# The first projection of a fused two-block transformer: raw rows turned at once, the root of the norm on the outputs, first loads in chunks, zero products ahead

**Profile.** How to read it: one execution, slowest core, us unless ns; L and a number is a source line. 1 busy time by engine, 2 the same in 40 slices (tenths; PEclk the granted TensorE clock), 3 DMA queues, 4 the chain that set the end, 5 groups by cost and what they waited for, 6 DMA issues and landing times.

```text
span 1094.2 us, 14036 instructions
## 1 busy us (share of the span) xinstructions
PE 1078.3 (99%) x5856; PEld 928.6 (85%) x5856; DVE 726.8 (66%) x782; ACT 523.3 (48%) x593; POOL 59.0 (5%) x109
## 2 busy tenths in 40 slices
PE   6999999999999999999999999999999999999998
PEld 4989898898888888998888888888888887888886
DVE  4666575567878676675656877868757388574654
ACT  5655555354444445334445454444664465453441
POOL 2200000000000000000001000000211010000000
PEclk9999999999999999999999999999999999999999
DMA  9845454456685755454635767685234463655531
GB/s 354 340 173 173 167 199 154 173 198 227 263 339 211 302 191 212 160 191 163 238 126 213 276 261 311 234 305 188 106 143 166 163 250 119 227 193 192 192 116 39
DMA packets 32911, 225.68 MB, mean 206 GB/s; under 512 B 4264, under 2 KB 4452, under 8 KB 8144
## 3 DMA queue, kind: packets, MB, share of 16 engines
q1 hardware_dynamic: 26640, 188.03, 46.3%
q0 software_dynamic: 5824, 35.64, 9.1%
q10 hardware_dynamic: 384, 1.10, 0.3%
HBM read 223.68 MB, written 1.87 MB: 206 GB/s over the span
## 4 chain that ended last, share of the span: by engine, by line
PE 96%; DVE 2%; ACT 1%; DMA 0%; issue 0%; POOL 0%; ACTq 0%
PE ps L528 48%; PE ps L509 19%; PE ps L485 11%; PE ps L512 10%; PE ps L793 1%; PE ps L772 1%; PE ps L589 1%; DVE lo L1610 1%; PE ps L936 0%; PE ps L982 0%; DMA h<-in_x 0%; PE ps L599 0%; PE ps L994 0%; PE ps L915 0%; PE ps L782 0%
## 5 line engine op out<-in xcount | busy, mean ns | idle before, releaser
L1610 DVE TENSOR_TENSOR lo<-raw,hi 128x2048 fp32r<-128x2048 f32 x161 | 368.1, 2289 | 172.9 <-ACT hi L1102 172.6
L1102 ACT ACTIVATE hi<-raw 128x2048 fp32r<-128x2048 f32 x161 | 307.8, 1914 | 256.7 <-PE ps L528 142.4
L509 PE MATMUL ps<-xt,hi 128*128 128x512 f32 x896 | 245.4, 395 | 0.0
L528 PE MATMUL ps<-hi,yt_hi 128*128 128x512 f32 x544 | 213.5, 392 | 0.0
L528 PE MATMUL ps<-hi,yt_lo 128*128 128x512 f32 x544 | 212.0, 390 | 0.0
L528 PE MATMUL ps<-lo,yt_hi 128*128 128x512 f32 x544 | 211.9, 390 | 0.0
L509 PEld LDWEIGHTS ps<-xt,hi 128*128 128x128 f32 x896 | 154.3, 189 | 21.5
L512 PEld LDWEIGHTS ps<-xt,lo 128*128 128x128 f32 x896 | 137.4, 189 | 19.0
L512 PE MATMUL ps<-xt,lo 128*128 128x256 f32 x896 | 142.4, 281 | 0.0
L528 PE MATMUL ps<-hi,xt 128*128 128x512 f32 x384 | 129.5, 403 | 1.0 <-DVE lo L1610 0.9
L528 PEld LDWEIGHTS ps<-hi,yt_lo 128*128 128x128 f32 x544 | 102.1, 188 | 21.4
(11 more groups left out here) (260 smaller groups left out, 1055.4 us busy)
## 6 DMA issues: line engine op xcount, KB each, us to landing
raw<-in_weights SPq DMA_DIRECT2D x176, 1024.0 KB, 4.9
work<-in_w_ada POOLq DMA_DIRECT2D x16, 1536.0 KB, 7.5
work<-in_gains POOLq DMA_DIRECT2D x6, 512.0 KB, 4.2
work<-mod_rows POOLq DMA_DIRECT2D x6, 512.0 KB, 5.6
h<-in_x SPq DMA_DIRECT2D x2, 512.0 KB, 5.9
work<-in_gains ACTq DMA_DIRECT2D x2, 512.0 KB, 7.2
work<-in_mem POOLq DMA_DIRECT2D x2, 512.0 KB, 8.8
work<-in_pool SPq DMA_DIRECT2D x1, 1024.0 KB, 14.8
```

Source lines behind the costliest of these rows:

```text
L509: pe.matmul(o, hi[:, slot, k, js], flat(x[2][:, b * HC + k]), start=(b == 0 and k == 0), stop=False, skip_group_check=True)
L528: mm = pe.matmul(ps[:, n, :], xs[:, c, t * P:(t + 1) * P], ws[:, slot, k, :], start=(first and k == 0 and i == 0), stop=(last and k == HC ...
L1102: act.activation(hi[:, p % RING], raw[:, p % RING], ACT.Copy).then_inc(hi_ready, 1)
L1610: dve.tensor_tensor(lo[:, p % RING], raw[:, p % RING], hi[:, p % RING].bitcast(F32), ALU.subtract)\
```

**Starting point.**

| what | value |
| --- | --- |
| time, median of 3 (range) | 1095.98 us (1095.84 to 1096.12) |
| the profiled execution's own time / its span | 1096.0 us / 1094.2 us |
| TensorE busy | 1078.3 us (99%) |
| VectorE busy | 726.8 us (66%) |
| ScalarE busy | 523.3 us (48%) |
| share of TensorE in the chain that ended last | 96% |
| granted TensorE clock in every 5 us stretch from 0 to 60 us | 1.00 |
| DMA share 5 to 40 us; 40 to 45 us | 1.01 to 1.03; 0.58 |

**Reference program.**

```python
def rms_norm(x, g):
    xf = x.astype(jnp.float32)
    y = xf * lax.rsqrt(jnp.mean(xf * xf, axis=-1, keepdims=True) + EPS)
    return (y * g.astype(jnp.float32)).astype(x.dtype)
...
    # first_block, layer 0; x is 256 x 1024
    hn = rms_norm(h, norm_mix_g[l])
    h = h + even_mixer(hn, ...)
...
    # even_mixer: w_in is 1024 x 2048, four units of 512 columns: q, k, v, u
    proj = h @ w_in
    q = proj[..., :A_QK_COLS].reshape(B, S, A_HEADS, 2, A_QK_DIM)
    k = proj[..., A_QK_COLS:2 * A_QK_COLS].reshape(B, S, A_HEADS, 2, A_QK_DIM)
    v = proj[..., 2 * A_QK_COLS:2 * A_QK_COLS + A_WIDTH].reshape(B, S, A_HEADS, A_V_DIM)
    u = proj[..., 2 * A_QK_COLS + A_WIDTH:]
    o = diff_attention(...)           # softmax(q k^T * scale + bias), two maps, times v
    y = multi_scale_pool(u, pool_w, pool_scale)
    return jnp.concatenate([o, y], axis=-1) @ w_out
```

**Change tried.** The raw rows of x are turned as soon as they land, with no norm. The gain of the norm (one value for each feature, brought onto partitions by a turn of its own) is multiplied in where the turned rows are split. The root (one value for each row) is applied later: to u and v as they are copied out, to k by a row `key_scale` that two products spread over all partitions, to q in the scale of the attention's logits. The first tile's rows come in two halves and the first two weight halves in four chunks each; TensorE goes through unit u by weight half, and both tiles within it, where before it finished one tile first. 28 bf16 products of zeros precede everything on TensorE. The squares and roots of x move behind the first four splits on ScalarE and behind the loads of bias and `mem` on GpSimd.

```diff
@@ -96,6 +96,12 @@
+def split_count(p):
+
+
+    return HC * (p + 1) if p < 2 else 2 * HC + p - 1
+
+
...
+    def first_bank(t, j, r):
+
+        return 4 + 2 * j + r if t == 0 else 2 + 2 * j + r
...
-            pe.wait_ge(lo_ready, POS[(u, b)] + HC)
+            pe.wait_ge(lo_ready, split_count(POS[(u, b)]))
...
-            o = claim(4, "bias_row")
+            o = claim(6, "bias_row")
...
+        def first_rows(t):
+
+            for j in range(2):
+                pe.wait_ge(loaded[f"x0_{j}" if t == 0 else "x1"], 16)
+                for r in range(2):
+                    label = ("mix0", t, j, r)
+                    o = claim(first_bank(t, j, r), label)
+                    for k in range(2):
+                        c = j * HC + 2 * r + k
+                        mm = pe.transpose(o[:, k * P:(k + 1) * P], h[:, t, c * P:(c + 1) * P], ident[:, :])
+                    filled_by(mm, label)
+
+        def key_scales():
+
+            o = claim(6, "key_scale")
+            for t in range(T):
+                pe.wait_ge(*rstd_done.at(("mix0", t)))
+                c = stat_tiles.index(("mix0", t))
+                mm = pe.matmul(o[:, t * P:(t + 1) * P], rstd[:, c:c + 1].to_broadcast((P, P)), ident[:, :],
+                               start=True, stop=True, skip_group_check=True)
+            filled_by(mm, "key_scale")
+
+        pe.wait_ge(set_up, 1)
+        for n in range(28):
+            mm = pe.matmul(ps[:, 2, 0:P], mask_bf[:, :], mask_bf[:, :], start=True, stop=True)
+        mm.then_inc(warmed, 1)
         pe.wait_ge(loaded["ident"], 16)
-        transposes("mix0", 0)
-        bias_rows()
-        unit_x(UNIT["l0_u"], XT, (0, 1), "mix0",
-               {**{(0, 0, k): first_lo(k) for k in range(HC)}, (0, 1, 2): lambda: transposes("mix0", 1)})
+        pe.wait_ge(loaded["gain_mix0"], 16)
+        o = claim(3, "gain_col")
+        filled_by(pe.transpose(o[:, 0:KC], gain_rows, ident[0:KC, 0:KC]), "gain_col")
+        first_rows(0)
+        u = UNIT["l0_u"]
+        for b in range(2):
+            if b == 1:
+                bias_rows()
+            for t in range(T):
+                if t == 1:
+                    if b == 0:
+                        first_rows(1)
+                    for r in range(2):
+                        pe.wait_ge(*read(("mix0", 1, b, r)))
+                if b == 0:
+                    claim(t, ("u", u, t))
+                mm = tile_half(u, b, XT, t, t, b == 0, b == 1,
+                               {(b, 0, k): first_lo(HC * b + k) for k in range(HC)}, (b, t))
+                if b == 1 and t == 0:
+                    filled_by(mm, ("u", u, 0))
+                if t == 1:
+                    used(mm, u, b, ("u", u, 1) if b else None)
         unit_w(UNIT["l0_q"], XT, (2, 3))
 
-        unit_w(UNIT["l0_k"], XT, (0, 1))
+        unit_w(UNIT["l0_k"], XT, (0, 1), hooks={(0, 2): key_scales})
         pe.wait_ge(loaded["pool"], 32)
         evicted(UNIT["l0_u"])
...
-        sp.dma_start(h[:, 0, :], d["x"][0:P, :]).then_inc(loaded["x0"], 16)
-        sp.dma_start(ident[:, :], d["ident"]).then_inc(loaded["ident"], 16)
-        sp.dma_start(h[:, 1, :], d["x"][P:S, :]).then_inc(loaded["x1"], 16)
+        for j in range(2):
+            half = slice(j * NB, (j + 1) * NB)
+            sp.dma_start(h[:, 0, half], d["x"][0:P, half]).then_inc(loaded[f"x0_{j}"], 16)
+        for p, (u, b) in enumerate(ORDER[0:2]):
+            if p == 1:
+                sp.dma_start(h[:, 1, :], d["x"][P:S, :]).then_inc(loaded["x1"], 16)
+            for k in range(HC):
+                sp.dma_start(raw[:, p, k], d["weights"][2 * u + b][:, k]).then_inc(chunk_landed[HC * p + k], 16)
         for p, (u, b) in enumerate(ORDER):
+
+            if p < 2:
+                continue
 
             if p == 6:
                 sp.dma_start(flat(pool_w), d["pool_w"]).then_inc(loaded["pool"], 16)
                 sp.dma_start(work[:, 5120:7168], d["pool"]).then_inc(loaded["pool"], 16)
             if p >= RING:
-                sp.wait_ge(lo_ready, p - RING + HC)
+                sp.wait_ge(lo_ready, split_count(p - RING))
             sp.dma_start(raw[:, p % RING], d["weights"][2 * u + b]).then_inc(landed[p % RING], 16)
...
+        def landings(p):
+
+            return p // RING + (p % RING > 1)
+
+        def hi_chunk(p, k):
+
+            halves[0] = p + 1
+            act.wait_ge(chunk_landed[HC * p + k], 16)
+            act.activation(hi[:, p, k], raw[:, p, k], ACT.Copy).then_inc(hi_ready, 1)
+
+        def first_hi(t, j, r):
+
+            act.wait_ge(*fill(("mix0", t, j, r)))
+            for k in range(2):
+                c = j * HC + 2 * r + k
+                ins = act.activation(xt_hi[:, c, t * P:(t + 1) * P], bank(("mix0", t, j, r))[:, k * P:(k + 1) * P],
+                                     ACT.Copy, scale=gain_col[:, c:c + 1])
+            ins.then_inc(*x_hi.up((t, j, r)))
...
-        act.dma_start(gain, d["gains"][0:1, :].to_broadcast((P, D))).then_inc(loaded["gain_mix0"], 16)
+        act.dma_start(ident[:, :], d["ident"]).then_inc(loaded["ident"], 16)
+        act.dma_start(gain_rows, d["gains"][0].rearrange("(c p) -> c p", c=KC)).then_inc(loaded["gain_mix0"], 16)
         act.dma_start(bucket_m[0:BUCKETS, :], d["bucket"]).then_inc(loaded["rel"], 16)
         act.dma_start(rel[0:BUCKETS, :], d["rel_bias"]).then_inc(loaded["rel"], 16)
+        act.wait_ge(*fill("gain_col"))
+        act.activation(gain_col[:, :], bank("gain_col")[:, 0:KC], ACT.Copy).then_inc(*free("gain_col"))
+        act.wait_ge(*read("gain_col"))
+        for p in range(2):
+            first_hi(0, p, 0)
+            hi_chunk(p, 0)
+            first_hi(0, p, 1)
+            for k in range(1, HC):
+                hi_chunk(p, k)
+            for r in range(2):
+                first_hi(1, p, r)
+        act.wait_ge(*fill("bias_row"))
+        act.activation(bias_row[0:4, :], bank("bias_row")[0:4, 0:384], ACT.Copy).then_inc(*free("bias_row"))
+        for k in range(2, RING):
+            hi_half(k)
+        act.dma_start(gain, d["gains"][1:2, :].to_broadcast((P, D))).then_inc(loaded["gain_mem"], 16)
         for t in range(T):
-            act.wait_ge(loaded[f"x{t}"], 16)
+            for load in (("x0_0", "x0_1") if t == 0 else ("x1",)):
+                act.wait_ge(loaded[load], 16)
             for b in range(2):
                 sum_squares("mix0", t, b, h[:, t, :])
-        turned_hi_part("mix0", 0, 0, xt_hi)
-        hi_half(0)
...
-        act.wait_ge(*fill("bias_row"))
-        act.activation(bias_row[0:4, :], bank("bias_row")[0:4, 0:384], ACT.Copy).then_inc(*free("bias_row"))
-        hi_half(1)
-        turned_hi_parts("mix0", 1, xt_hi)
...
-        act.wait_ge(*normed.at(("mix0", T - 1)))
-        act.dma_start(gain, d["gains"][1:2, :].to_broadcast((P, D))).then_inc(loaded["gain_mem"], 16)
-        for k in range(2, RING):
-            hi_half(k)
...
-        copy0(UNIT["l0_u"], u_nat[:, 0, :])
+        first_rstd = stat_tiles.index(("mix0", 0))
+        copy0(UNIT["l0_u"], u_nat[:, 0, :], lambda: act.wait_ge(*rstd_done.at(("mix0", 0))),
+              rstd[:, first_rstd:first_rstd + 1])
         copy0(UNIT["l0_q"], q_t[:, 0:2, :])
+        act.wait_ge(*fill("key_scale"))
+        act.activation(key_scale, bank("key_scale")[:, 0:S], ACT.Copy).then_inc(*free("key_scale"))
         act.wait_ge(loaded["mem"], 32)
         for t in range(T):
-            act.wait_ge(*fill(("mix0", t, 1)))
-        copy0(UNIT["l0_k"], k_t[:, 0:2, :])
+        stream(UNIT["l0_k"])
...
                 .then_inc(*free(("pool_t", b)))
+        for n in range(2):
+            act.wait_ge(*read(("u", UNIT["l0_k"], n)))
...
-        act.activation(v_nat[:, 0, :], bank(("u", UNIT["l0_v"], 0)), ACT.Copy).then_inc(*free(("u", UNIT["l0_v"], 0)))
+        act.activation(v_nat[:, 0, :], bank(("u", UNIT["l0_v"], 0)), ACT.Copy,
+                       scale=rstd[:, first_rstd:first_rstd + 1]).then_inc(*free(("u", UNIT["l0_v"], 0)))
...
+        def lo_chunk(p, k):
+
+            halves[0] = p + 1
+            dve.wait_ge(hi_ready, HC * p + k + 1)
+            dve.tensor_tensor(lo[:, p, k], raw[:, p, k], hi[:, p, k].bitcast(F32), ALU.subtract).then_inc(lo_ready, 1)
+
+        def first_lo(t, j, r):
+
+            dve.wait_ge(*x_hi.at((t, j, r)))
+            ts = slice(t * P, (t + 1) * P)
+            for k in range(2):
+                c = j * HC + 2 * r + k
+                ins = dve.scalar_tensor_tensor(xt_lo[:, c, ts], bank(("mix0", t, j, r))[:, k * P:(k + 1) * P],
+                                               gain_col[:, c:c + 1], xt_hi[:, c, ts].bitcast(F32), ALU.mult,
+                                               ALU.subtract)
+            ins.then_inc(*free(("mix0", t, j, r)))
...
-        scaled_row("mix0", 0, h)
-        turned_lo_part("mix0", 0, 0, xt_lo, xt_hi)
-        lo_half(0)
-        turned_lo_part("mix0", 0, 1, xt_lo, xt_hi)
-        scaled_row("mix0", 1, h)
-        lo_half(1)
-        turned_lo_parts("mix0", 1, xt_lo, xt_hi)
```

(79 more changed lines are left out.)

**Estimate beforehand.** TensorE was taken to bound the kernel, so only its start could shrink: 7 + 11 + 2.5 + 1 = 21.5 us to q against 28.09, 6.6 us saved less 0.5, or 6.1, giving 1089.9 us, range 1087.3 to 1092.6.

**Outcome.** Run time stayed within half a per cent, down by 0.28%.

| what | before | after |
| --- | --- | --- |
| time, median of 7 runs (range) | 1096.12 us (1095.84 to 1096.28) | 1092.8 us (1091.92 to 1094.73) |
| ratio, 95% interval | | 0.9972 [0.9961, 0.9983] |
| profiled execution, its span | 1096.0, 1094.2 us | 1092.1, 1090.3 us |
| TensorE busy | 1078.3 us | 1081.1 us |

The changed kernel is 3.3 us faster, about half of what was forecast, and its executions lie 2.8 us apart, where those of the kernel before lie 0.4 us apart.

A forecast was written before the change was run, and what follows sets the result against it.

The forecast's parts named there:

- squares, root and scaling go from the path: Start of the kernel: about 4 us of norm work leaves the chain from the first rows to unit u's first product.
- VectorE paces that stretch anyway: Start of unit u: eight weight quarters of 0.62 us and sixteen small splits on VectorE come to about 9 us.
- all 48 products of u at 0.23 us: Unit u on TensorE: 48 products at the late pace of 0.23 us each, 11 us.
- The first product came later than 7 us: Start of unit u: its first product was put at 7 us, against 13.06 us before.
- 2.5 us for all 16 turns and the bias product: Unit u on TensorE: the 16 turnings and the bias product add about 2.5 us to the products.
- The start of q, forecast at 21.5 us: End of unit u: q begins at 21.5 us against 28.09, 6.6 us saved.
- the wait for the second tile's split: Within unit u: TensorE waits about 1 us for the split of the second tile's rows.
- Key-scale products: Two added key-scale products cost an estimated 0.5 us, taken off the 6.6 us saved.
- the saving should hold behind u: Behind unit u: the saving stays; bias masked by about 58 us, its reader now at about 62 instead of 69.
- I gave the bias copies 3 us more: GpSimd: roots now ahead of the bias copies may cost them 3 us of their slack.
- The forecast's way to the slow side: Before the attention: 2 KB loads, late roots and bias copies in a full DMA cause 9 us waits, about 1099 us; slower 0.03.

**Why the prediction was right in its direction and wrong in its size.**

The forecast was 1089.9 us (1087.3 to 1092.6), a gain of 6.1 us. The kernel took 1092.8 us, a gain of 3.3 us, just outside the range. The direction and its reason hold, and a term of the sum was too small.

- **Main cause of the gain: the norm left the chain.** The forecast said that squares, root and scaling go from the path that leads to the first product, and that all of it passes to the end since TensorE has no gaps. With no chunked loads and no zero products the kernel took 1093.93 us against 1096.2 before, ratio 0.9982 [0.9972, 0.9991]: 2.3 of the 3.3 us. In its profile the first product of u comes 3.91 us earlier than before (9.15 us against 13.06), while u itself takes 1.17 us longer. The run also kept the new order within u (by weight half, both tiles within it), whose own share is not measured; it cannot move the first product. The chunked loads add about 0.7 us (1093.22 without zero products) and the zero products 0.3 to 0.4 us; both are smaller than the spread of the executions. For the chunks, eight of ten executions are faster than the fastest without them; for the zero products the times show nothing. Zero products alone, on the kernel before, did nothing (1096.19 us).
- **The step that failed: "VectorE paces that stretch anyway", with all 48 products of u at 0.23 us.** I took the clock as unimportant at the start. The first tile's 12 products, 2.75 us at that pace, took 3.91 us in the profiled execution whose products ran at the full pace: the second quarter of the weights was held by VectorE, the other two by their loads. They took 5.29 us in another execution, where they started 0.43 us apart with the weights already split. There TensorE's clock paces them, not VectorE.
- **The first product came later than 7 us:** at 7.68 and 8.16 us in two profiled executions of the change. The first 256 KB of weights are picked up at 6.27 and 6.75 us, and the split on two engines and its hand-overs take 1.4 us more.
- **The turns were counted twice.** The sum has 2.5 us for all 16 turns and the bias product behind the first product, but the first tile's eight turns are over before it. What came behind it took 1.04 us for eight turns and 0.73 us for the bias product, 1.8 us in all. This hid 0.7 us of the miss, by luck.
- **The start of q, forecast at 21.5 us, is all of this together.** In the execution at the full pace the first product was 0.68 us late, the 48 products took 12.44 us instead of 11, turns and bias product 0.73 us less than the 2.5, and the wait for the second tile's split 1.31 us instead of 1: 21.5 + 0.68 + 1.44 - 0.73 + 0.31 = 23.20 us, as measured. In the one at half pace the products took 13.85 us: 21.5 + 1.16 + 2.85 - 0.69 + 0.32 = 25.14 us, as measured. Before, q started at 27.93 us by the same view (28.09 in the chain of waits, which the forecast used), so 4.73 and 2.79 us were gained there, not 6.6.
- **Key-scale products:** forecast 0.5 us, measured 0.44.
- **The bias: "the saving should hold behind u" was nearly right.** I gave the bias copies 3 us more and saw about 4 us of slack left. In fact the first mask began 6.4 us later, at 63.19 us instead of 56.82: the copy through DRAM was issued at 26.35 us instead of 20.73 and took 27.8 us instead of 24.5, and the last load behind it took 7.8 us instead of 5.9. TensorE lost 0.34 us by it at 96 us. In the slower profiled execution of the change, with a copy of 27.9 us but a last load of 5.9 us, the bias came in time. So in the faster of the two the bias chain already sets a limit. The forecast's way to the slow side, waits of 9 us before the attention, did not come. Leaving the bias at zero did not lower the median (1093.35 us), but its executions had a lower mean clock than the fastest of the change.
- **The spread was not foreseen.** Before, the first unit was held by the split of the second weight half at 18.7 us, and the slow pace up to 16.6 us lay hidden ahead of it: the executions of one set agree within 0.5 us. The change took that cover away. The two profiled executions of the change start q 1.94 us apart: 0.48 us by the later first product, 1.38 by the first tile's 12 products (5.29 against 3.91 us), 0.08 by the rest; 1.5 us of it reach the end, as the bias was late in the faster one. The kernel with the bias at zero shows a third course: the clock fell to 0.50 between 8 and 12 us, and it took 1092.93 us. With 34 more zero products in TensorE's two waits, four of five executions took 1091.41 to 1092.12 us; in the fifth the first weights came at 8.01 us, the clock fell, and it took 1094.0 us. A printed clock of 0.50 stands only in these last two profiles; the half pace at the very start is read from the spacing of the products, where 1.00 is printed. For the executions without a profile only the mean is known. In 12 of the 13 of the change it falls as the time rises (0.999 at 1091.73 to 1092.10 us, 0.997 at 1094.47 to 1094.73), but that the clock decides each of them is an inference, and how they share the spread between the landing of the first weights and the clock stays open: a late landing both delays the products and lengthens the idle time ahead of them.

The Trainium skill, page "TensorE: Matmul & The Clock Gate", section "What's actually happening", says that the number of slow products at a kernel's start varies between runs of the same kernel. The traces agree: the changed kernel began u once with products 0.23 us apart wherever their weights were at hand, and once with 0.43 us.

**What to carry to other kernels.**

When a change frees the start of a kernel from a long chain, price the first products at the pace that TensorE shows at its own start, not at its later one (here 0.43 against 0.23 us). Read that pace from the spacing of equal products: the printed clock was 1.00 here at both paces. Look also whether a wait that is about to go had been hiding the slow pace. The zero products did nothing ahead of a wait of 5.82 us, in the kernel where the slow pace was hidden. Ahead of 1.4 to 2.7 us, the full pace from the first product on is seen in one profile of three with these 28 zero products alone, and since those waits hang on a DMA landing, the kernel takes over the landing's variation: read several executions and not one. And a helper chain with slack (here the bias through DRAM) must be moved up along with the work, or the slack is what pays for the gain.

**What the runs showed of the hardware that was not expected.**

- The mean granted clock does not tell of a start at half pace. In an execution of the changed kernel of 1093.62 us the column read 1.00 from 5 to 15 us and the mean 1.000, while products of 512 columns started 0.43 us apart until 13 us and 0.23 us apart from 15.85 us. The spacing of equal products is the surer sign.
- In two of the profiled executions, that of the kernel with the bias at zero and that with 34 more zero products, the granted clock was 1.00 (2.4 GHz) behind the zero products and the eight turns. It fell to 0.50 (1.2 GHz) at about the time when the first products of u began, at 8.4 and 9.4 us. TensorE had stood idle ahead of it from 5.7 to 8.4 us in the one and from 7.1 to 9.4 us in the other. It was back at 1.00 at 12 and 14 us.
- The first 256 KB of weights, from the same instructions in the same order ahead of them, were picked up by ScalarE at 6.27, 6.75, 7.01 and 8.01 us in four executions: two of the changed kernel, one with the bias at zero, one with the further zero products.
